# Norm work moved into the eviction callbacks, and deferred statistics in the pre-pass, in a two-layer mLSTM and pooling network

## The diff under test

The gain multiply and the square of a tile become a function of their own, `norm_piece`. Before the MLP and before the gate (the PLE part) of both layers it is now called tile by tile in the eviction callback of the product ahead (`out`, `po`, `w2`), right behind the residual add. In the last norm, square and gain multiply go into the callback of the last product (`ev2`, layer 1 alone); there the multiply is in place, on the tile that the square reads. In the pre-pass, the statistics of stage A come behind the first pair of stages C and B. The norms at the start of each layer stay as they were.

```diff
-        def norm(hT, gi, T, dst, want_rb=True, rc=None):
+        def norm_piece(hT, gi, T, dst, c):
+            B.ts("dve", dst[c][:, 0:T], hT[c][:, 0:T], vecs3[:, gi, c:c + 1], ALU.mult)
+            B.act(sq[c][:, 0:T], hT[c][:, 0:T], AF.Square)
+
+        def norm(hT, gi, T, dst, want_rb=True, rc=None, pieces_done=False, defer=False):
             nch = T // 128
-            for c in range(8):
-                B.ts("dve", dst[c][:, 0:T], hT[c][:, 0:T], vecs3[:, gi, c:c + 1], ALU.mult)
-                B.act(sq[c][:, 0:T], hT[c][:, 0:T], AF.Square)
...
+            if not pieces_done:
                 for c in range(8):
...
+                    norm_piece(hT, gi, T, dst, c)
+
+            def stats():
...
+            if defer:
+                return stats
+            stats()
@@ pre-pass
             for pb in range(PB - 1, 0, -1):
+                fin = None
                 if pb - 1 >= 1:
-                    stageA(pb - 1)
+                    fin = stageA(pb - 1, defer=True)
...
                 for i in range(4):
                     stageC_chunk(pb + 1, 3 - i)
                     stageB_chunk(pb, i)
+                    if i == 0 and fin is not None:
+                        fin()
@@ mlp_and_ple
-            norm(hT, 2 + layer, T, xnT)
+            norm(hT, 2 + layer, T, xnT, pieces_done=True)
...
-                linA(sl, j, 1, h1T, T, lambda m, b_: B.tt("dve", hT[m][:, 0:T], b_, hT[m][:, 0:T], ALU.add))
+                def evw2(m, b_):
+                    B.tt("dve", hT[m][:, 0:T], b_, hT[m][:, 0:T], ALU.add)
+                    norm_piece(hT, 4 + layer, T, xnT, m)
+                linA(sl, j, 1, h1T, T, evw2)
...
-            norm(hT, 4 + layer, T, xnT)
+            norm(hT, 4 + layer, T, xnT, pieces_done=True)
...
                 B.tt("dve", t_[:, 0:T], b_, gt[m][:, 0:T], ALU.mult)
                 B.tt("dve", hT[m][:, 0:T], t_[:, 0:T], hT[m][:, 0:T], ALU.add)
+                if layer == 1:
+                    B.act(sq[m][:, 0:T], hT[m][:, 0:T], AF.Square)
+                    B.ts("dve", hT[m][:, 0:T], hT[m][:, 0:T], vecs3[:, 6, m:m + 1], ALU.mult)
@@ end of layer 0's mixer (evo, gain 2); layer 1's has the same with gain 3 (evo1)
-                linA(sl, j * 4, 4, hgT, T, lambda m, b_: B.tt("dve", hT[m][:, 0:T], b_, hT[m][:, 0:T], ALU.add))
+                def evo(m, b_):
+                    B.tt("dve", hT[m][:, 0:T], b_, hT[m][:, 0:T], ALU.add)
+                    norm_piece(hT, 2, T, xnT, m)
+                linA(sl, j * 4, 4, hgT, T, evo)
@@ L1.final
-            for c in range(8):
-                B.act(sq[c][:, 0:T], hT[c][:, 0:T], AF.Square)
...
-            for c in range(8):
-                B.ts("dve", hT[c][:, 0:T], hT[c][:, 0:T], vecs3[:, 6, c:c + 1], ALU.mult)
```

More of the change, by code:

```diff
@@ L685, in load_block_T @@
                     x_issue()
-        def norm(hT, gi, T, dst, want_rb=True, rc=None):
+        def norm_piece(hT, gi, T, dst, c):
+            B.ts("dve", dst[c][:, 0:T], hT[c][:, 0:T], vecs3[:, gi, c:c + 1], ALU.mult)
+            B.act(sq[c][:, 0:T], hT[c][:, 0:T], AF.Square)
+        def norm(hT, gi, T, dst, want_rb=True, rc=None, pieces_done=False, defer=False):
             nch = T // 128
-            for c in range(8):
-                B.ts("dve", dst[c][:, 0:T], hT[c][:, 0:T], vecs3[:, gi, c:c + 1], ALU.mult)
-                B.act(sq[c][:, 0:T], hT[c][:, 0:T], AF.Square)
-            if want_rb:
-                bk = B.bank()
-                for c in range(8):
[L695 to L700, removed]
-                    for c in range(8):
-                        B.mm(bk[:, ch:ch + 1], sq[c][:, ch * 128:(ch + 1) * 128], onesb[:, 0:1], start=(c == 0), stop=(c == 7))
-                B.act(rc[:, 0:nch], bk[:, 0:nch], AF.Sqrt, bias=EPS, scale=1.0 / 1024.0)
-                B.recip(rc[:, 0:nch], rc[:, 0:nch])
+            if not pieces_done:
+                for c in range(8):
+                    norm_piece(hT, gi, T, dst, c)
+            def stats():
+                if want_rb:
+                    bk = B.bank()
+                    for c in range(8):
+                        B.mm(bk[:, 0:T], onesb, sq[c][:, 0:T], start=(c == 0), stop=(c == 7))
+                    B.act(rb[:, 0:T], bk[:, 0:T], AF.Sqrt, bias=EPS, scale=1.0 / 1024.0)
+                    B.recip(rb[:, 0:T], rb[:, 0:T])
+                if rc is not None:
+                    bk = B.bank()
+                    for ch in range(nch):
+                        for c in range(8):
+                            B.mm(bk[:, ch:ch + 1], sq[c][:, ch * 128:(ch + 1) * 128], onesb[:, 0:1], start=(c == 0), stop=(c == 7))
+                    B.act(rc[:, 0:nch], bk[:, 0:nch], AF.Sqrt, bias=EPS, scale=1.0 / 1024.0)
+                    B.recip(rc[:, 0:nch], rc[:, 0:nch])
+            if defer:
+                return stats
+            stats()
         def linA(slabv, m0, nm, rhs_list, T, evac):
@@ L787, in _build_body, with stageA @@
             pst = {"dprev": ones4}
-            def stageA(pb):
+            def stageA(pb, defer=False):
                 par = pb % 2
                 load_block_T(hbuf[par][0], pb * 512, 4, hbuf[par][1])
-                norm(hbuf[par][0], 0, 512, pxn[par], want_rb=False, rc=prc[par])
+                return norm(hbuf[par][0], 0, 512, pxn[par], want_rb=False, rc=prc[par], defer=defer)
             def stageB_chunk(pb, ch):
@@ L1124, in layer1, with evo1 @@
                 sl = use_slab("po%d" % j)
-                linA(sl, j * 4, 4, zT, T, lambda m, b_: B.tt("dve", hT[m][:, 0:T], b_, hT[m][:, 0:T], ALU.add))
+                def evo1(m, b_):
+                    B.tt("dve", hT[m][:, 0:T], b_, hT[m][:, 0:T], ALU.add)
+                    norm_piece(hT, 3, T, xnT, m)
+                linA(sl, j * 4, 4, zT, T, evo1)
             mlp_and_ple(hT, 1, T, tok0, 4, pT[1], tok0)
             sc.tag = "L1.final"
-            for c in range(8):
-                B.act(sq[c][:, 0:T], hT[c][:, 0:T], AF.Square)
             bk = B.bank()
```

## The computation

```
def rmsnorm(x, gain):
    y = x * lax.rsqrt(jnp.mean(jnp.square(x), axis=-1, keepdims=True) + EPS)
    return y * gain
h = x                                    # (4, 8192, 1024) fp32
for i in range(2):                       # layer 0: mLSTM mixer, layer 1: pooling mixer
    xn = rmsnorm(h, norm_mix[i])
    mix = mlstm_mixer(xn, ...) if i == 0 else pool_mixer(xn, ...)
    h = h + mix                          # both mixers end in a product with a 1024x1024 weight
    h = h + square(relu(rmsnorm(h, norm_mlp[i]) @ w1[i])) @ w2[i]          # 1024 -> 4096 -> 1024
    gate = sigmoid(rmsnorm(h, norm_ple[i]) @ ple_gate_w[i] + ple_gate_b[i])
    h = h + gate * (p[i] @ ple_w[i])
return rmsnorm(h, norm_final)
```

## Where the time went without the edit

| | before |
|---|---|
| time, median of 2 runs | 5299.26 us (5269.4 to 5329.12) |
| time of the profiled execution | 5267.78 us |
| span of the profiled core (slowest of 8) | 5266.2 us |
| spans of the 8 cores | 5207.1 to 5266.2 us |
| mean granted TensorE clock, 8 cores | 0.851 to 0.860 |
| TensorE matmul busy | 3994.6 us (76%) |
| VectorE busy | 2145.0 us (41%) |
| ScalarE busy | 1556.7 us (30%) |
| mean busy share of DMA, kinds of packets | 29.6% + 11.0% |
| chain that ended last, by engine | PE 63%, DVE 12%, DMA 11%, ACT 7%, issue 6% |

### Its profile

The page is one execution under the profiler, slowest core; times in us unless marked ns, Lnnn a source line. Parts: engine busy times, 40 slices in busy tenths (PEclk is TensorE's granted clock), DMA queues, the critical chain, the costliest instruction groups (busy, mean ns, idle before and its releaser), DMA issues.

```text
span 5266.2 us, 64921 instructions; the slowest of 8 cores (5207.1 to 5266.2 us)
## 1 busy us (share of the span) xinstructions
PE 3994.6 (76%) x21167; PEld 2011.4 (38%) x21510; DVE 2145.0 (41%) x3877; ACT 1556.7 (30%) x2803; POOL 165.2 (3%) x165
## 2 busy tenths in 40 slices
PE   3676556669688959985988599859975997699688
PEld 2343333334334424443443344334433443344443
DVE  1443333453534353435243534353335334532433
ACT  1222222232423232323232323232323232322332
POOL 0010110000000000000000000000000000000000
PEclk8777677779789979997998799879987997899798
DMA  5798896304233323322433143314331333134452
GB/s 103 110 107 111 115 115 106 86 35 150 83 128 110 104 95 138 114 99 87 150 118 108 61 158 128 115 71 144 125 134 49 130 136 119 66 122 146 147 182 100
DMA packets 225444, 593.12 MB, mean 113 GB/s; under 512 B 95200, under 2 KB 144736, under 8 KB 174304
## 3 DMA queue, kind: packets, MB, share of 16 engines
q1 hardware_dynamic: 120448, 536.22, 29.6%
q0 software_dynamic: 104672, 52.73, 11.0%
HBM read 608.67 MB, written 84.88 MB: 132 GB/s over the span
## 4 chain that ended last, share of the span: by engine, by line
PE 63%; DVE 12%; DMA 11%; ACT 7%; issue 6%; SPq 0%; DVEq 0%; POOL 0%; ACTq 0%; POOLq 0%
PE ps L249 60%; DVE sb L274 6%; ACT sb L271 5%; DVE sb L298 4%; DMA sb<-wscr 3%; DMA sb<-x 3%; PE ps L253 3%; DMA kvscr<-sb 2%; ACT L271 1%; DMA out<-sb 1%; DVE sb L288 1%; DVE sb L311 1%; DMA wscr<-mlstm_w_in 1%; DMA sb<-kvscr 1%; ACT sb L303 1%
## 5 line engine op out<-in xcount | busy, mean ns | idle before, releaser
L249 PE MATMUL ps<-sb 128*128 128x512 bf16 (+5 forms) x19773 | 3708.6, 340 | 778.7 <-ACT sb L271 348.5
L249 PEld LDWEIGHTS ps<-sb 128*128 128x128 bf16 x20116 | 1783.7, 103 | 2708.2 <-issue 1174.6
L271 ACT ACTIVATE sb<-sb 128x512 bf16<-128x512 f32 (+5 forms) x1882 | 1050.7, 574 | 2002.5 <-DVE sb L274 1242.3
L274 DVE TENSOR_TENSOR sb<-ps,sb 128x512 f32<-128x512 f32 (+2 forms) x715 | 488.4, 691 | 1192.0 <-PE ps L249 1123.6
L298 DVE SCALAR_TENSOR_TENSOR sb<-ps,sb 128x512 f32<-128x512 f32 (+3 forms) x769 | 448.5, 584 | 695.6 <-PE ps L249 678.2
L253 PE MATMUL ps<-sb 128*128 128x128 f32 (+1 forms) x1394 | 290.8, 380 | 480.3 <-DMA sb<-x 172.6
L271 ACT ACTIVATE sb<-ps,sb 128x512 bf16<-128x512 f32 (+1 forms) x338 | 226.0, 690 | 817.6 <-PE ps L249 564.5
L253 PEld LDWEIGHTS ps<-sb 128*128 128x128 f32 (+1 forms) x1394 | 231.1, 196 | 533.8 <-issue 528.6
L274 DVE TENSOR_TENSOR sb<-sb 128x4 f32<-128x4 f32 (+4 forms) x421 | 254.8, 605 | 126.0 <-ACT sb L271 93.2
L298 DVE SCALAR_TENSOR_TENSOR sb<-sb,ps 128x256 f32<-128x256 f32 x504 | 242.4, 481 | 103.2 <-PE ps L249 50.0
L288 DVE TENSOR_SCALAR sb<-sb 128x512 bf16<-128x512 f32 (+3 forms) x659 | 254.0, 451 | 59.5 <-DMA sb<-ple_gate_b 52.9
(11 more groups left out here) (24 smaller groups left out, 100.7 us busy)
## 6 DMA issues: line engine op xcount, KB each, us to landing
sb<-wscr SPq DMA_DIRECT2D x397, 1024.0 KB, 5.2
sb<-x SPq DMA_DIRECT2D x93, 512.0 KB, 4.1
wscr<-mlp_w POOLq DMA_DIRECT2D x16, 1024.0 KB, 31.0
wscr<-mlp_w POOLq DMA_DIRECT2D x64, 256.0 KB, 18.1
out<-sb SPq DMA_DIRECT2D x32, 512.0 KB, 2.6
sb<-wscr SPq DMA_DIRECT2D x25, 512.0 KB, 3.8
sb<-p SPq DMA_DIRECT2D x65, 128.0 KB, 4.5
kvscr<-sb SPq DMA_DIRECT2D x29, 257.0 KB, 6.1
```

Source lines behind the costliest of these rows:

```text
L249: self.sc.add("pe", lambda e, o=out.ap, l=lhsT.ap, r=rhs.ap: e.matmul(o, lhsT=l, rhs=r, start=start, stop=stop), reads=[lhsT, rhs], writes ...
L271: self.sc.add("act", lambda e, o=out.ap, i=in_.ap: e.activation(o, i, func, **kw), reads=reads, writes=[out])
L274: self.sc.add(eng, lambda e, o=out.ap, a=in0.ap, b=in1.ap: e.tensor_tensor(o, a, b, op), reads=[in0, in1], writes=[out])
```

## Expected

TensorE was taken to bound the long products, with the change acting at the seams where it waits. Terms of -24, -27 and +48 us summed to about -3 us, giving 5290 us, range 5240 to 5335 us.

## Timing with the edit

Run time went up by 0.64%.

The changed kernel takes 1.0064 of the time of the kernel before, with a 95% interval of 1.0041 to 1.0087. On 5288 us that is 34 us more (22 to 46).

A forecast was written before the change was run, and what follows sets the result against it.

The forecast's parts named there:

- The last norm, +48 us: Last norm, 8 blocks: VectorE waits for ScalarE's square, 10 us lost, 4 us back; net 6 us each, 48 us lost.
- The pre-pass, -27 us: Pre-pass, 13 blocks: the state update's first VectorE operation starts when the multiplies end; 2.1 us each, 27 us saved.
- The gate norms, -24 us: Before the gate, 16 full blocks: TensorE no longer follows eight VectorE gain multiplies; 1.5 us each, 24 us saved.
- The MLP norms, nothing: Before the MLP: nothing gained, as TensorE waits for its weight slab, which comes after the reciprocal.
- strongest way to the other side: Pre-pass saving goes into waits for its stores and the last norm loses its full 10 us a block: 5355 us.

## Looking back

### Why the prediction was wrong

The main cause of the result is the last norm. There the change puts ScalarE's square between two VectorE operations of one tile, and the second overwrites what the square reads. VectorE bounds this product, so each of the waits, but for that of the last tile, lengthens it: 2.77 us a tile instead of 1.39. With the last norm alone put back, the kernel went from 1.0064 to 0.9977 of the time before, and the stretch from the gate norm's square root to the first output store from 40.9 to 34.3 us, 53 us in 8 blocks. The stretches are from the trace of one execution each, averaged over 7 blocks and 8 cores; a mean core span below is the time that a core took, averaged over several executions.

The prediction's sum was -24 - 27 + 48 = -3 us, and it gave 5290 us. Measured was +34 us.

- **The last norm, +48 us: right in mechanism and nearly in size.** It measured +53. The wait was priced at 1.25 us in each of eight tiles, with the multiply, 10 us; it was 1.38 us in seven, 9.7 us, as the eighth runs beside the sums and the square root. The return at the end of it, priced at 4 us, was 3.0, from reciprocal to first store 5.0 us before and 1.96 after. With the multiply written to other tiles the wait fell away, and a tile took 1.99 us: 0.78 us of the 1.38 were the wait, 0.60 the multiply.
- **The pre-pass, -27 us: this step failed, and is the largest part of the miss.** The prediction gave 2.1 us in each of 13 blocks, since the first state multiply needn't wait for the statistics, and took back only 0.8 us for TensorE's small products. It overlooked that VectorE works in order: the deferred reciprocal stands ahead of the second state multiply, and waits 2.17 us for a table load and a square root. The first step became 2.35 us shorter, the second 2.5 us longer (12.08 us instead of 9.61 from the first multiply to the second). With the statistics moved behind the second state update it was 9.62 us again. With the deferral alone in the kernel before, the mean core span was 5224.8 ± 3.8 us against 5223.6 ± 2.3. The Trainium skill, "DVE: scalar operands, raw-bit mode, write accounting and state across instructions", section "Flops that outlive an instruction", calls VectorE's queue "one in-order queue"; the trace agrees, with the multiply at 546.53 right behind the reciprocal at 546.42.
- **Behind that wait TensorE was slow, which no term had.** In the changed kernel, after waiting 3.15 us, the 39 products of the second pair took 8.36 us at a granted clock of 0.68; before, after 1.62 us, the same 39 took 6.02 us at 1.00. It is so throughout: over the first six blocks of eight cores, this run of TensorE averaged a granted clock of 0.92 before, with 30 of 48 at 1.00, against 0.73 in the changed kernel and 0.71 with the deferral alone, none at 1.00. The run took 8.59 us in the changed kernel, against 6.07 (medians), and the third multiply comes 2.5 us later for it. Whether the longer wait brought the clock down stays open: with the deferred statistics moved behind the second state update TensorE again waited 1.62 us there, and the run still averaged 0.80, none at 1.00.
- **The gate norms, -24 us: right in mechanism, too large.** It was priced as eight multiplies at 0.41 us against TensorE's 0.23, 1.5 us. But VectorE began its multiplies at 2123.44, 0.95 us before TensorE took up its last statistics product at 2124.39, so that some tiles were ready: in the kernel before only four products were 0.40 us apart, instead of the eight priced. The stretches show 0.7 us a norm, 11 us in 16. With only the last norm put back, the kernel was at 0.9977 (0.9957 to 0.9997), 12 us less, and by the mean core span 6.0 ± 3.4 us less. Some of the 11 us went back in layer 0's mixer, which was 0.4 us a block longer, a term that the prediction did not have and no run explains.
- **The MLP norms, nothing: right.** TensorE waits for its weight slab either way, and the stretches of the two MLPs moved by -0.2 and +0.2 us.

So the two savings came to 11 us instead of 51, and the loss to 53 instead of 48. That sums to +42, or +45 with the mixer, inside the interval of 22 to 46. The prediction had named as its strongest way to the other side that the pre-pass saving is swallowed by waits for stores and the last norm loses its full 10 us a block. The first half came, but for another reason: in the first six blocks, which store nothing, the saving went into the order of VectorE's queue and TensorE's clock. The second half did not: the norm lost 6.6 us a block.

### What to carry to other kernels

- Before an operation goes into an eviction callback, ask which engine bounds that product. In the MLP's last product VectorE has 5.6 us of idle time a tile and the multiply is free; in a product of two passes that VectorE bounds it costs its full time, here 0.60 us a tile, and a wait on top if it overwrites what another engine has still to read, here 0.78 us.
- One pair of traces can mislead on a term of 20 us: the pre-pass ended anywhere from 997 to 1019 us with the same code. Stretches that hardly scatter (35.0 and 40.9 us, equal within 0.1 us on all eight cores) decide what whole times can't.
- A deferred step takes its waits with it. Look at each engine's queue at the new place, and at what stands behind: a reciprocal that waits 2.17 us for ScalarE holds every later VectorE operation.
- A saving of operations that ran one after another counts only from the moment the next engine could have started, less what was already ready then.

### What the runs showed of the hardware

- A VectorE operation of 128x512 in fp32 that needs the result of the one just ahead started 0.80 us after it, one that doesn't 0.61 us after it (2348.96 to 2349.76 with the multiply into tiles of its own; 2335.91 to 2336.52 in the kernel before). The add itself is shown as 0.69 us in both.
- The reciprocal of 128x512 in fp32 takes VectorE 3.35 us, eight times a gain multiply of that size (3.25 us for eight).
- TensorE's products of 512 columns started 0.427 us apart from 2009.83 to 2014.5, behind a wait of 2.50 us for a transfer, at a granted clock of 0.50 (1.2 GHz), and 0.216 us apart from 2015 on, at 1.00 (2.4 GHz), in the kernel before on core 6. The Trainium skill, "TensorE: Matmul & The Clock Gate", section "Part 1: The HAM clock gate", states 426.7 ns at 1.2 GHz and 215.7 ns at 2.4 GHz from start to start for this size; the trace agrees with both. The 114.79/509 = 0.23 us that the prediction took is a mean over both levels, with some products missing from the record.
